# A modulation block behind each input product, a reordered mixer, interleaved attention units and a last expert round that stays on chip

## The chip, the cores and the metric

The kernel runs on one core of one Trainium2 chip. Its time is the device time in microseconds (us) of one execution. The engines are TensorE (PE, with PEld for its weight loads), VectorE (DVE), ScalarE (ACT), GpSimd (POOL) and SyncE (SP); each takes its instructions in the order in which the program lists them for it, and they meet at semaphores. SP, ACT and POOL also issue DMA transfers.

## The reference: two layers for prompt and latent tokens

All arithmetic is fp32. There are 128 prompt tokens and 256 sample tokens, so three tiles of 128, of width D = 1024. Each group of tokens has its own conditioning vector, from which a modulation of 6 x 1024 values per layer is made:

```
mod = silu(cond) @ w_mod[l] + b_mod[l]       # shift, scale, gate for the mixer and for the feed-forward
hn  = rmsnorm(x) * (1 + scale) + shift
layer 0: proj = hn @ w_in                    # 1024 -> x, g (LRU) and b, c, v (short conv), 512 each
         xc = conv4(x);  r, i = sigmoid(block_diag(xc))      # two directions
         log_a = -8 r softplus(-lam);  a = exp(log_a);  h = scan(a, sqrt(1 - a*a) * (i * xc))
         mix = [ (h_fwd + h_bwd) * gelu(g) , b * conv3(c * v) ] @ w_out
         x += gate * mix;   x += gate2 * swiglu(hn2)
layer 1: mix = attention @ w_o               # prompt: own keys; sample: 2-D window, bias, cached context keys
         x += gate * mix
         x += gate2 * sum over the top 2 of 8 experts of  weight * swiglu_e(hn2)
y = rmsnorm(x) * final_g
```

Outputs are y of both groups, the scan's end states, and the new keys and values.

## The kernel before, in words

Tokens lie with features on the partitions (`hn_t`, 8 chunks of 128 x 386 columns: prompt, a gap of two, sample) for products whose weights are stationary, and in tiles of 128 tokens for norms and residuals (`x`).

**Front (layer 0).** `w_mod` of both layers is 24 modulation blocks of 512 columns, 2 MB each, loaded by SP in two units of 1 MB into four slots (`mod_block`, L548). SP's wait `mod_used >= n - 3` lets unit n be loaded when unit n - 4 has been used. PE multiplies a block with `cond` in four groups of 32 rows (L1560), ACT copies the partial sums (L780, `mod_out`), PE adds them up with a small product (`mod_sums`, L1572 and L1576), and ACT takes the sums (`take_sums`, L766 and L769). Blocks that hold gates become rows: ACT copies them to `mod_row`, POOL adds the bias and stores them to `mod_rows` in DRAM (L658, L660), from where ACT loads them as broadcast rows `gate_b` (`gate_in`, L842).

The 36 `items` are the input products, each 8 chunks into one of five PSUM banks: kinds x, c, then 16 small gate products (L1625), v, b, g; x and v are taken from PSUM by DVE, the others by ACT. The 2 MB slabs of `w_in` come in the order x, c, v, b, g (`IN_ORDER`, L540), four modulation blocks' loads behind each slab (`MOD_SPLIT`, L493), and PE works off these four blocks after the fourth product of the kind (`mod_blocks`, L1641). Behind the last gate product ACT runs, for each direction, four Exp, four Tanh and, after DVE, one Sqrt (L880 to L887); DVE makes tanh/(tanh - 1) with a `reciprocal` (L1220 to L1222), multiplies, scans (L1237, L1239).

Then PE computes the output product (`product`, L1650: two slabs, three tiles, 48 matmuls of 512 columns) once all sums are done and taken (L1657 to L1664). ACT, when the gate rows have been stored, loads `gate_b`, and issues nine fills of zeros to `y_rows` (L899), a table in DRAM with 3 x 128 rows for each expert and 128 spare ones: two tiles of each expert and the spare rows. Behind them in ACT's order stands the split of the first SwiGLU weights (`split_high_ffn(0)`, L927); DVE has the other half of that split and then `residual(0)` (L1288).

**Middle.** The SwiGLU and the experts split fp32 values into a high and a low part and add three products for each; ACT makes the high parts, DVE subtracts to get the low ones.

**Attention (layer 1).** `units` are (tile, head) pairs: 16 heads of tile 1, 16 of tile 2 (sample), then 16 of tile 0 (prompt). In step u PE computes the scores of unit u (L1764 to L1769), turns the probabilities of u - 2 (L1535) and multiplies u - 3 with the values (L1794); DVE takes the maximum (L1378) and copies the turned probabilities (L1356), ACT makes the Exp (L1016). After a tile's last head DVE scales the output (`output_scaled`, L1363), PE turns it, DVE takes it to `hn_t` (`output_in`, L1373). When all three are there, PE runs the product with `w_o`, slab by slab (`product(2, ...)`, L1819).

**Experts.** DVE and PE route each token to two experts, and DVE writes a list of rounds (eight, and one more for each further tile of 128 tokens; nine here). Each engine loops over the rounds with `Fori`. In a round of 36 weight units of up to 1 MB, PE gathers and turns 128 tokens (`xg`), and computes the expert; ACT and DVE split unit u + 6 behind unit u (L1025, L1397). At a round's end ACT copies the result to `y_out` (L1078) and POOL stores it to the round's rows of `y_rows` (L697), then gathers the tokens of the next round (L679, L682).

**End.** After the last round POOL collects each token's two rows from `y_rows` with six indirect DMAs (L704), ACT and DVE weight, gate and add them (L1084, L1520 to L1523), then the norm and the scaling by `final_g` (L1528), and ACT issues the stores of y. SP meanwhile loads six more units that nobody reads.

Of the kernel before, what the change touches and what calls it, by code (L numbers as in the profile page):

```python
# [23 lines left out]
F32 = mybir.dt.float32  # L24
F32R = mybir.dt.float32r
I32 = mybir.dt.int32
# [78 lines left out]
LIST_ROW, LIST_N = ROUNDS_MAX, 2 * ROUNDS_MAX  # L105
# [30 lines left out]
def hybrid_step(nc, consts, x_prompt, x_sample, state_lru, cache_k, cache_v, c, c_ctx, norm1_g, norm2_g,  # L136
# [5 lines left out]
    with ctx:  # L142
# [26 lines left out]
        with ExitStack() as first:  # L169
# [6 lines left out]
            fin_b = first.enter_context(nc.sbuf_tensor("fin_b", [P, D], F32))  # L176
        e_lo = [sb(f"e_lo{n}", [P, BLOCK, E_UNIT], F32R) for n in range(2)]
# [23 lines left out]
        def at(off, *dims):  # L201
# [4 lines left out]
            if len(dims) == 3:  # L206
# [60 lines left out]
        got = [e_raw[1][:, 0:3, :].rearrange("p s f -> p (s f)")[:, n * TILES * D:(n + 1) * TILES * D]  # L267
               .rearrange("p (t d) -> p t d", t=TILES) for n in range(2)]
# [26 lines left out]
        over = sb("over", [1, 2 * ROUNDS_MAX + 1], I32)  # L295
# [61 lines left out]
        first_ok, pos_ok, weights_ok = sem("first_result_ok"), sem("pos_ok"), sem("weights_ok")  # L357
# [25 lines left out]
        def last_use(n):  # L383
# [3 lines left out]
            if n < F_OUT:  # L387
                return pj, first_item["xcvbg"[n]] + 4
# [92 lines left out]

        def columns_of(n, t):

            return slice(0, S0) if n == 2 and t == 0 else slice(TOK[t], TOK[t] + P)
# [5 lines left out]
        IN_ORDER = [0, 3, 4, 2, 1]  # L490
        QKV_ORDER = [2, 3, 0, 1, 4, 5]

        MOD_SPLIT = {"x": (4, 8), "c": (8, 12), "v": (12, 16), "b": (16, 20), "g": (20, 24)}  # L493
# [22 lines left out]
        first_item = {}  # L516
        for n, (kind, m, eng) in enumerate(items):
            first_item.setdefault(kind, n)
# [3 lines left out]
        units = [(t, h) for t in (1, 2, 0) for h in range(HEADS)]  # L522
# [12 lines left out]
        def _(sp):  # L535
# [18 lines left out]
            for f in range(5):  # L554
                g = IN_ORDER[f]
                fill(F_IN + f, slab(F_IN + f), win[:, :, g * 512:(g + 1) * 512])
                for b in range(*MOD_SPLIT["xcvbg"[f]]):
                    mod_block(b)
            for f in range(2):
                fill(F_OUT + f, slab(F_OUT + f), w_out[0].rearrange(kview, p=P)[:, :, f * 512:(f + 1) * 512])  # L560
# [69 lines left out]
            for c in range(BLOCK):  # L630
                sp.wait_ge(e_used, rounds * ROUND + (USED_BASE + c - 11))
                unit_fill(0, c)
# [3 lines left out]
        def _(pool):  # L636
# [13 lines left out]
            pool.memset(hn_t[:, :, T_PROMPT:S0], 0.0).then_inc(gap_ok, 1)  # L650

# [24 lines left out]
            rounds = pool.value_load(over[0:1, LIST_N:LIST_N + 1], min_val=EXPERTS, max_val=ROUNDS_MAX)  # L676
# [13 lines left out]
            with pool.Fori(0, rounds) as i:  # L690
# [10 lines left out]
            pool.wait_ge(pos_ok, 1)  # L701
            for t in range(TILES):
                for k in range(2):
                    pool.indirect_dma_start(  # L704
                        out=got[k][:, t, :], out_offset=None, in_=y_rows,
                        in_offset=bass.IndirectOffsetOnAxis(ap=pos_i[:, 3 * k + t:3 * k + t + 1], axis=0),
                    ).then_inc(collected[t], 16)
            for t in range(TILES):
                pool.wait_ge(collected[t], 16 * 2)


        @block.scalar
        def _(act):
# [26 lines left out]
            act.dma_start(x[:, 0, :], x_prompt[0]).then_inc(s_x, 16)  # L740
            act.dma_start(x[:, 1:3, :], x_sample[0].rearrange("(t p) d -> p t d", p=P)).then_inc(s_x, 16)
            act.wait_ge(bdz, 1)
            for d in range(2):
                for g, wt in enumerate((lru_wa, lru_wx)):
                    for b in range(2):

                        dst = bd[64 * b:64 * b + 64, (2 * d + g) * LC:(2 * d + g + 1) * LC, 64 * b:64 * b + 64]
                        src = wt[0, d].rearrange("(c b) i j -> b i c j", b=2)[b]
                        act.dma_start(dst, src).then_inc(s_bd, 16)
            act.dma_start(router[:, :, :], w_router[0].rearrange("(k p) e -> p k e", p=P)).then_inc(s_router, 16)  # L750


            act.wait_ge(cols_ok, 1)
            act.wait_ge(cond_zero, 1)
# [17 lines left out]
            def mod_out(*blocks):  # L772

                for b in blocks:
                    if b >= 2:
                        if b != 12:
                            take_sums(b - 2)
                        act.wait_ge(mod_sum, b - 1)
                    act.wait_ge(mod_used, 2 * b + 2)
                    act.activation(mod_part[:, b % 2, :], ps[:, 6 + b % 2, :], ACT.Copy).then_inc(mod_copied, 1)  # L780
                    if b == 11:
                        take_sums(10)

            def squares(n):

                for t in range(TILES):
# [4 lines left out]
                    if n in (0, 4):  # L791
# [10 lines left out]
            def norm(n):  # L802
# [5 lines left out]
                if n == 4:  # L808
                    return
                act.wait_ge(rms_ok, n + 1)  # L810
                act.activation(xn_tok[:, 1, :], x[:, 1, :], ACT.Copy, scale=stats[:, n, 1:2]).then_inc(xn_act, 1)
                if n == 0:
                    mod_out(0, 1)
# [37 lines left out]
            mods_before = {"c": (4, 5, 6, 7), "gate": (8, 9, 10, 11), "g": (16, 17, 18, 19)}  # L851
            for n, (kind, m, eng) in enumerate(items):
                if eng != "a":
                    continue
                if m == 0 and kind in mods_before:
                    mod_out(*mods_before[kind])
# [1081 lines left out]
```

## Time and profile before

| | us |
|---|---|
| runs before (three) | 1882.77, 1883.53, 1887.25 |
| median | 1883.53 |
| the profiled execution, its own time | 1887.33 |
| its span in the trace | 1885.6 |
| PE busy | 1694.1 (90%) |
| DVE busy | 1122.5 (60%) |
| ACT busy | 923.1 (49%) |
| POOL busy | 75.6 (4%) |

The page divides the span in 40 slices of 47 us and gives for each the busy share of an engine in tenths. These two rows of it show PE, and the mean share of the 16 DMA engines:

```
PE   4897888699999699999859999999999999999991
DMA  9665469343323451500429899999999999999994
```

Slices 0 to 6 are the front, 7 to 13 the SwiGLU, 13 to 19 the attention with its products, 21 to 39 the nine expert rounds. A busy PE is not always at its peak clock; the granted clock is in the rows below as a share of the full one, and a share between 0.5 and 1 is a mean over times at either of its two levels.

### The profile page before, as it was taken

How to read it: one execution, taken by the hardware profiler on the slowest of the kernel's cores; microseconds unless marked ns; L12 is line 12 of the kernel's file. 1: busy time of each engine (PE TensorE's matmuls, PEld its weight loads, DVE VectorE, ACT ScalarE, POOL GpSimd, SP SyncE). 2: the span in 40 equal slices, each digit the busy share in tenths (PEclk: the TensorE clock that was granted, in tenths of full speed). 3: DMA queues.
4: the chain of work that ended last, by engine and by line, in shares of the span. 5: the costliest groups of instructions: out<-in, count | busy, mean ns of one | idle time of the engine just before them, and what ended most of it. 6: DMA issues, size and time to landing. Idle time of an engine off the chain costs nothing.

```text
span 1885.6 us, 21382 instructions
## 1 busy us (share of the span) xinstructions
PE 1694.1 (90%) x7965; PEld 1314.2 (70%) x7965; DVE 1122.5 (60%) x1030; ACT 923.1 (49%) x962; POOL 75.6 (4%) x62
## 2 busy tenths in 40 slices
PE   4897888699999699999859999999999999999991
PEld 2343443588888599875458888888888888878781
DVE  1207401433333562343368898979797979797976
ACT  3033110433322422221227686868686868686864
POOL 1000000000000020000000000000000000000001
PEclk9888889799999899997859999999999999999996
DMA  9665469343323451500429899999999999999994
GB/s 329 246 240 195 180 243 385 103 134 127 102 85 134 98 148 56 206 7 1 151 94 354 304 396 349 396 348 396 347 396 350 396 349 396 349 396 349 396 349 147
DMA packets 253307, 472.76 MB, mean 251 GB/s; under 512 B 32349, under 2 KB 84281, under 8 KB 253257
## 3 DMA queue, kind: packets, MB, share of 16 engines
q1 hardware_dynamic: 230128, 438.33, 64.4%
q10 hardware_dynamic: 19272, 20.56, 3.2%
q0 software_dynamic: 3856, 13.18, 1.9%
q8 instruction: 35, 0.57, 0.1%
q14 instruction: 16, 0.12, 0.0%
HBM read 454.17 MB, written 17.86 MB: 250 GB/s over the span
## 4 chain that ended last, share of the span: by engine, by line
PE 75%; DVE 9%; DMA 5%; ACT 4%; issue 3%; ACTq 2%; POOL 0%; DVEq 0%; SPq 0%; POOLq 0%
PE ps L1872 26%; PE ps L1885 11%; PE ps L1671 10%; PE ps L1635 5%; PE ps L1688 5%; PE ps L1535 4%; PE ps L1727 3%; DMA ring<-in_w_in_dram 3%; DVE e_lo L1397 2%; PE ps L1650 2%; ACT e_hi L1025 2%; PE ps L1742 2%; ACTq L899 2%; PE ps L1794 1%; PE ps L1560 1%
## 5 line engine op out<-in xcount | busy, mean ns | idle before, releaser
L1397 DVE TENSOR_TENSOR e_lo<-e_raw,e_hi 128x2048 fp32r<-128x2048 f32 (+1 forms) x330 | 690.7, 2116 | 117.6 <-ACT e_hi L1025 114.3
L1025 ACT ACTIVATE e_hi<-e_raw 128x2048 fp32r<-128x2048 f32 (+1 forms) x330 | 580.6, 1774 | 127.4 <-PE ps L1872 90.5
L1872 PE MATMUL ps<-e_hi,e_x 128*128 128x512 f32 (+1 forms) x1728 | 511.4, 376 | 7.2 <-DVE e_x L1492 7.2
L1872 PEld LDWEIGHTS ps<-e_hi,e_x 128*128 128x128 f32 x1728 | 316.6, 189 | 66.9 <-issue 10.9
L1872 PE MATMUL ps<-e_lo,e_x 128*128 128x512 f32 (+1 forms) x864 | 321.9, 373 | 0.0
L1885 PE MATMUL ps<-e_hi,e_h 128*128 128x512 f32 x792 | 221.7, 391 | 0.0
L1872 PEld LDWEIGHTS ps<-e_lo,e_x 128*128 128x128 f32 x864 | 163.4, 189 | 27.1
L1671 PE MATMUL ps<-split,hi_x 128*128 128x512 f32 (+1 forms) x576 | 172.3, 384 | 4.8 <-DVE lo_x L1284 4.8
L1885 PEld LDWEIGHTS ps<-e_hi,e_h 128*128 128x128 f32 x792 | 147.5, 188 | 29.6
L1885 PE MATMUL ps<-e_lo,e_h 128*128 128x512 f32 x396 | 122.1, 390 | 0.0
L1635 PE MATMUL ps<-hn_t,ring 128*128 128x386 f32 x320 | 113.9, 518 | 8.8 <-DMA ring<-in_w_in_dram 8.8
L1671 PEld LDWEIGHTS ps<-split,hi_x 128*128 128x128 f32 x576 | 104.1, 191 | 24.4 <-issue 5.2
L1671 PE MATMUL ps<-split,lo_x 128*128 128x512 f32 (+1 forms) x288 | 109.0, 378 | 0.0
L1635 PEld LDWEIGHTS ps<-hn_t,ring 128*128 128x128 f32 x320 | 64.1, 203 | 54.6 <-issue 14.5
L1273 DVE TENSOR_TENSOR split<-ring,split 128x1024 fp32r<-128x1024 f32 (+1 forms) x48 | 52.1, 1131 | 78.6 <-ACT split L907 78.6
L1885 PEld LDWEIGHTS ps<-e_lo,e_h 128*128 128x128 f32 x396 | 74.4, 188 | 15.6
L1688 PE MATMUL ps<-extra_split,h_split 128*128 128x512 f32 x264 | 78.6, 397 | 0.7 <-DVE h_split L1310 0.7
L1560 PE MATMUL ps<-ring,work 128*32 128x512 f32 x288 | 48.0, 767 | 27.4 <-DMA ring<-in_w_mod_dram 17.6
L936 ACT ACTIVATE work<-ps 128x256 f32<-128x256 f32 (+1 forms) x36 | 13.2, 366 | 112.9 <-PE ps L1671 112.9
L1071 ACT ACTIVATE e_h<-ps 128x512 fp32r<-128x512 f32 (+1 forms) x54 | 30.5, 564 | 70.0 <-PE ps L1535 70.0
L1299 DVE TENSOR_TENSOR work<-work,ps 128x256 f32<-128x256 f32 (+1 forms) x36 | 14.3, 398 | 84.6 <-ACT work L936 84.5
L907 ACT ACTIVATE split<-ring 128x1024 fp32r<-128x1024 f32 (+1 forms) x48 | 43.3, 977 | 42.8 <-issue 42.8
(248 smaller groups left out, 1857.2 us busy)
## 6 DMA issues: line engine op xcount, KB each, us to landing
e_raw<-in_moe_w_gate_dram SPq DMA_DIRECT2D x94, 1024.0 KB, 10.6
e_raw<-in_moe_w_up_dram SPq DMA_DIRECT2D x92, 1024.0 KB, 11.1
e_raw<-in_moe_w_down_dram SPq DMA_DIRECT2D x90, 1024.0 KB, 11.0
ring<-in_w_mod_dram SPq DMA_DIRECT2D x36, 1024.0 KB, 9.9
mod_extra<-in_w_mod_dram SPq DMA_DIRECT2D x12, 1024.0 KB, 13.1
ring<-in_w_qkv_dram SPq DMA_DIRECT2D x6, 2048.0 KB, 8.8
ring<-in_w_in_dram SPq DMA_DIRECT2D x5, 2048.0 KB, 16.7
ring<-in_ffn_w_gate_dram SPq DMA_DIRECT2D x10, 1024.0 KB, 8.0
```

Source lines behind the costliest of these rows:

```text
L907: act.activation(high, raw, ACT.Copy).then_inc(hi_ok, 1)
L1025: act.activation(high_part(c), raw(c), ACT.Copy).then_inc(hi_ok, 1)
L1273: dve.tensor_tensor(low, raw, high.bitcast(F32), ALU.subtract).then_inc(lo_ok, 1)
L1397: dve.tensor_tensor(low_part(c), raw(c), high_part(c).bitcast(F32), ALU.subtract).then_inc(lo_ok, 1)
L1535: return pe.transpose(dst, src, ident[0:src.shape[0], 0:src.shape[0]])
L1560: ins = pe.matmul(ps[32 * k:32 * k + 32, 6 + b % 2, :], cond[:, n % 2 * 4 + k, :], mod_unit(n)[:, k, :], start=(n % 2 == 0), stop=(n % 2 = ...
L1635: ins = pe.matmul(ps[:, n % PB, 0:W], slab(F_IN + f)[:, k, m * P:(m + 1) * P], hn_t[:, k, :], start=(k == 0), stop=(k == KC - 1))
L1671: ins = pe.matmul(ps[:, 0, 0:2 * w], xt(c_), split[:, j % 2, part, c_, 0:2 * w], start=(c_ == 0 and n == 0), stop=(c_ == KC - 1 and n == 2))
L1688: ins = pe.matmul(ps[:, 2 + 2 * k + hf, :], h_split[:, part, f, :], wt[:, f, hf * 512:(hf + 1) * 512], start=(j == 0 and f == 0 and i == 0 ...
L1727: ins = pe.matmul(ps[:, n % 6, 0:W], qk_split(n, part)[:, k, :], tokens[:, k, :], start=(k == 0 and i == 0), stop=(k == KC - 1 and i == 2))
L1872: ins = pe.matmul(out, e_x[:, xt, ci, :], wt[:, kk, :], start=(ci == 0 and m == 0), stop=(ci == KC - 1 and m == 2))
L1885: ins = pe.matmul(ps[:, 2 + hf, :], e_h[:, part, f, :], wt[:, ff, hf * 512:(hf + 1) * 512], start=(j == 0 and f == 0 and m == 0), stop=(j ...
```

## The change

- **Loads at the start.** SP doesn't wait for the vectors; it issues two modulation blocks, the tokens (before on ACT's queue), two more blocks, then slabs and blocks interleaved. The block-diagonal and router loads move from ACT's queue to POOL's. ACT loads the table of Silu ahead of its first use.
- **Front.** The kinds' order is x (4), c (1), the 16 gates, c (3), b (4), v (4), g (4). One modulation block follows each of the 20 input products, the column sums of a block follow the next product. ACT's decays and roots of the scan stand between these products.
- **Scan.** sqrt(1 - a*a) is made from tanh(log_a) * (1 + a*a) with the sign turned in the root's scale; no reciprocal.
- **Output product.** DVE finishes y by chunks of 128 (`y_ok` counts eight), the product takes the short-conv chunks first; the last block's sums and the turning of the states stand behind its first tile.
- **Zero fills.** The last expert has all three of its tiles zeroed (its first tile too).
- **Attention.** Prompt unit h stands behind sample unit h for h = 0 to 13, the last two behind sample unit 15. The product with `w_o` begins with tile 1, and the third output is turned behind it.
- **Last round.** The loops run one round less, and the last is written out behind them, without the splits and gathers for a next one. Its result is not stored: DVE computes which row the last round has (seven small operations before the list is ready); POOL makes, for each tile, a 128 x 128 matrix with a token's weight at its place in that round, PE turns these, and after the round multiplies them with `y_out` (ACT and DVE copy a half each). POOL collects the other results by tile during the last round, scales, adds, gates and adds them to x. DVE adds the last round's part, and the final norm goes by tile. SP stores y, and doesn't load six units ahead.

The core of the diff:

```diff
-        for g, (kind, eng) in enumerate((("x", "d"), ("c", "a"), ("gate", "a"), ("v", "d"), ("b", "a"), ("g", "a"))):
-            for m in range(16 if kind == "gate" else 4):
-                items.append((kind, m, eng))
+        for kind, eng, of in (("x", "d", range(4)), ("c", "a", range(1)), ("gate", "a", range(16)), ("c", "a", range(1, 4)),
+                              ("b", "a", range(4)), ("v", "d", range(4)), ("g", "a", range(4))):
+            items += [(kind, m, eng) for m in of]
...
-            sp.wait_ge(s_vec, 16 * 13)
-            for b in range(4):
+            for b in range(2):
+                mod_block(b)
+            sp.dma_start(x[:, 0, :], x_prompt[0]).then_inc(s_x, 16)
+            sp.dma_start(x[:, 1:3, :], x_sample[0].rearrange("(t p) d -> p t d", p=P)).then_inc(s_x, 16)
+            for b in range(2, 4):
                 mod_block(b)
...
-                if m == 3:
-                    mod_blocks(*MOD_SPLIT[kind])
+                if n:
+                    mod_sums(mod_with[n] - 1)
+                mod_block(mod_with[n])
...
-                ordered(dve.tensor_scalar(tmp, gr[d], -1.0, None, ALU.add))
-                ordered(dve.reciprocal(tmp, tmp))
-                dve.scalar_tensor_tensor(out=gr[d], in0=gr[d], scalar=2.0, in1=tmp,
-                                         op0=ALU.mult, op1=ALU.mult).then_inc(m_ok, 1)
+                ordered(dve.tensor_tensor(tmp, dec, dec, ALU.mult))
+                dve.scalar_tensor_tensor(out=gr[d], in0=tmp, scalar=1.0, in1=gr[d],
+                                         op0=ALU.add, op1=ALU.mult).then_inc(m_ok, 1)
...
+                        if (f, t) == (0, 0):
+                            pe.wait_ge(y_ok, i + 1)
...
+                    if (f, t) == (0, 0):
+                        mod_sums(MOD_BLOCKS - 1)
+                        pe.wait_ge(st_ok, 2)
+                        pe.wait_ge(mod_copied, MOD_BLOCKS)
+                        turn(ps[0:8, 7, 0:P], st8).then_inc(st_t, 1)
...
-            busy = [y_rows[(e * TILES + 1) * P:(e + 1) * TILES * P, :] for e in range(EXPERTS)]
+            busy = [y_rows[(e * TILES + (e < EXPERTS - 1)) * P:(e + 1) * TILES * P, :] for e in range(EXPERTS)]
...
-        units = [(t, h) for t in (1, 2, 0) for h in range(HEADS)]
+        PROMPT_AFTER = [*range(14), 15, 15]
+        units = []
+        for n in range(2 * HEADS):
+            units.append((1 + n // HEADS, n % HEADS))
+            for h in range(HEADS):
+                if PROMPT_AFTER[h] == n:
+                    units.append((0, h))
...
+            pe.wait_ge(o_ok, 2)
+            mixed(0, 1)
             turn_output(2)
+            mixed(0, 0)
             pe.wait_ge(o_ok, 3)
-            product(2, F_O, hn_t, lambda t, f: 3 * f + t)
+            mixed(0, 2).then_inc(ring_free[slot_of(F_O)], 1)
+            for t in range(TILES):
+                mixed(1, t).then_inc(out_ps, 1)
...
             for t in range(TILES):
+                a, b = got[:, 0, :], got[:, 1, :]
...
                 pool.wait_ge(collected[t], 16 * 2)
+                for k, v in enumerate((a, b)):
+                    ordered(pool.tensor_scalar(v, v, w12[:, k, t:t + 1], None, ALU.mult))
+                ordered(pool.tensor_tensor(a, a, b, ALU.add))
+                ordered(pool.tensor_tensor(a, a, gate_b[:, min(t, 1), :], ALU.mult))
+                pool.tensor_tensor(x[:, t, :], x[:, t, :], a, ALU.add).then_inc(summed, 1)
+                pool.wait_ge(summed, t + 1)
...
+            with dve.Fori(0, last) as i:
+                one_round(i, False)
+            one_round(last, True)
...
+            def last_added(t):
+
+                dve.wait_ge(fin_ps, t + 1)
+                dve.wait_ge(summed, t + 1)
+                b = ps[:, last_bank(t):last_bank(t) + 2, :].rearrange("p a b -> p (a b)")
+                ordered(dve.tensor_tensor(b, b, gate_b[:, min(t, 1), :], ALU.mult))
+                dve.tensor_tensor(x[:, t, :], x[:, t, :], b, ALU.add).then_inc(res_ok, 1)
...
+            for t in range(TILES):
+                for hf in range(2):
+                    ins = pe.matmul(ps[:, last_bank(t) + hf, :], last_turned[:, t * P:(t + 1) * P],
+                                    y_out[:, hf * 512:(hf + 1) * 512], start=True, stop=True)
+                ins.then_inc(fin_ps, 1)
```

## Rows read from the trace of the kernel before

**Rows 1.** Sums by stretch: length, busy (count) by engine, PE clock, DMA share, GB/s.
```profile
core 0: us, PE busy (x) PEld busy (x) DVE busy (x) ACT busy (x) POOL busy (x), PEclk, DMA share, GB/s
0.00:43.48 43.48, 19.52 (x122) 8.99 (x123) 7.82 (x26) 15.00 (x32) 5.87 (x12) 0.94 0.93 324
43.48:141.50 98.02, 87.67 (x329) 42.18 (x330) 15.38 (x42) 20.52 (x35) 3.43 (x3) 0.85 0.68 248
141.50:279.82 138.32, 111.29 (x458) 54.00 (x457) 57.06 (x44) 32.41 (x52) 7.25 (x6) 0.84 0.56 202
279.82:349.80 69.98, 46.84 (x121) 23.19 (x121) 18.53 (x31) 15.87 (x24) 3.53 (x5) 0.84 0.95 337
986.60:1848.94 862.34, 848.82 (x4050) 707.25 (x4050) 739.01 (x447) 639.65 (x480) 31.84 (x25) 1.00 0.99 364
1848.94:1885.60 36.66, 0.01 (x1) 0.00 (x0) 22.11 (x18) 13.12 (x16) 6.27 (x7) 0.57 0.39 143
```

**Rows 2.** Timeline of PE, front: start, length, line, names, count, idle before.
```profile
43.48 23.28 PE L1635 MATMUL ps<-hn_t,ring 128*128 128x386 f32 x64 [3.71 <-DMA ring<-in_w_in_dram]
66.69 2.78 PE L1560 MATMUL ps<-ring,work 128*32 128x512 f32 x24
...
95.28 0.95 PE L1576 MATMUL ps<-k_sb,work 128*128 128x2 f32 x8
96.08 15.83 PE L1635 MATMUL ps<-hn_t,ring 128*128 128x386 f32 x48
...
131.65 10.00 PE L1625 MATMUL ps<-work 128*128 128x386 f32 x30
...
279.82 41.44 PE L1650 MATMUL ps<-ring,xn 128*128 128x512 f32 x96 [0.52 <-ACT gate_b L766]
```

**Rows 3.** Timeline of SP's queue, its first issue.
```profile
7.68 2.19 SPq L548 DMA_DIRECT2D ring<-in_w_mod_dram  x3
```

**Rows 4.** Timeline of DVE, one of the scan's two reciprocals.
```profile
148.92 9.80 DVE L1221 RECIPROCAL work<-work 128x1544 f32<-128x1544 f32 x1
```

**Rows 5.** Timeline of ACT: the zero fills that it issues, and what follows.
```profile
288.39 33.21 ACTq L899 DMA_DIRECT2D y_rows<-route  x9
...
322.55 3.90 ACT L907 ACTIVATE split<-ring 128x1024 fp32r<-128x1024 f32 x4 [42.83 <-issue]
```

**Rows 6.** Timeline of PE, attention: two sample units, two prompt units, turning, product.
```profile
781.96 0.65 PE L1764 MATMUL ps<-work,k_sb 128*128 128x256 f32 x2
...
784.39 0.65 PE L1764 MATMUL ps<-work,k_sb 128*128 128x256 f32 x2
...
856.08 0.49 PE L1769 MATMUL ps<-work 64*128 64x128 f32 x2
...
856.93 0.49 PE L1769 MATMUL ps<-work 64*128 64x128 f32 x2
...
859.36 1.04 PE L1535 MATMUL ps<-k_sb,xn 128*128 128x128 f32 x8
...
878.75 44.23 PE L1650 MATMUL ps<-ring,hn_t 128*128 128x512 f32 x96 [1.32 <-DVE hn_t L1373]
```

**Rows 7.** Timelines of POOL and of DVE, where an operation of each met.
```profile
678.97 13.43 POOL L671 TENSOR_TENSOR work<-work,k_sb 128x6144 f32<-128x6144 f32 x1 [395.27 <-DMA work<-in_rpb_dram]
...
679.08 14.40 DVE L1329 TENSOR_TENSOR extra_split<-ring,extra_split 128x1024 fp32r<-128x1024 f32 x1 [3.38 <-ACT extra_split L961]
```

**Rows 8.** Timelines of DVE and of POOL, start of the ninth expert round.
```profile
1761.47 6.69 DVE L1397 TENSOR_TENSOR e_lo<-e_raw,e_hi 128x2048 fp32r<-128x2048 f32 x3 [1.03 <-ACT e_hi L1025]
...
1764.85 1.16 POOL L679 COPY idx_now<-idx_all 128x1 uint32 x1 [7.22 <-issue]
```

**Rows 9.** Timelines of PE and of DVE, end of the kernel.
```profile
1848.33 0.61 PE L1885 MATMUL ps<-e_hi,e_h 128*128 128x512 f32 x2
...
1864.48 1.28 DVE L1520 SCALAR_TENSOR_TENSOR e_raw<-e_raw,route 128x1024 f32<-128x1024 f32 x1 [8.36 <-ACT e_raw L1084]
...
1878.65 3.68 DVE L1528 SCALAR_TENSOR_TENSOR xn<-x,stats,fin_b 128x1024 f32<-128x1024 f32 x3
```

**Rows 10.** Timeline of DVE, a small operation of the routing.
```profile
972.24 0.14 DVE L1465 TENSOR_SCALAR over<-work 1x1 int32<-1x1 f32 x1
```

More of the change, by code:

```diff
@@ L689, in _ @@
             pool.sem_inc(y_free, 1)
-            with pool.Fori(0, rounds) as i:
+            pool.wait_ge(last_ok, 1)
+            pool.wait_ge(weights_ok, 1)
+            for t in range(TILES):
+                for k in range(2):
+                    ordered(pool.tensor_scalar((last_hot[t], got[:, 0, 0:P])[k], k_sb[:, C_IOTA + P:C_IOTA + 2 * P],
+                                               last_at[:, 3 * k + t:3 * k + t + 1], w12[:, k, t:t + 1],
+                                               ALU.is_equal, ALU.mult))
+                ordered(pool.tensor_tensor(last_hot[t], last_hot[t], got[:, 0, 0:P], ALU.add))
+            pool.sem_inc(last_hot_ok, 1)
+            with pool.Fori(0, last) as i:
                 row = pool.value_load(over[0:1, bass.ds(i + LIST_ROW, 1)], min_val=0, max_val=EXPERTS * P * TILES - P)
@@ L739, in _ @@
                 act.dma_start(dst, src).then_inc(s_vec, 16)
[L740 to L750, printed above, removed]
+            act.wait_ge(cond_zero, 1)
+            act.wait_ge(zero_ok, 1)
+            act.activation(small[0:1, 24:25], zeros[0:1, 0:1], ACT.Silu)
             act.wait_ge(cols_ok, 1)
-            act.wait_ge(cond_zero, 1)
             act.activation(cond[:, :, 0], cols[:, COL["c_ctx"]:COL["c_ctx"] + 8], ACT.Silu).then_inc(cond_ok, 1)
@@ L890, in _, with decays @@
-            mod_out(20, 21, 22, 23)
-            take_sums(22)
-            take_sums(23)
+            def decays(d):
+                if d:
+                    act.wait_ge(mix_ok, 1)
+                act.wait_ge(ev_a, ev_n[item_n["gate", 15]][1])
+                for ch in range(LC):
+                    act.activation(dec[:, ch, :], gr[d][:, ch, :], ACT.Exp,
+                                   scale=lamk[:, d * LC + ch:d * LC + ch + 1])
+                for ch in range(LC):
+                    ins = act.activation(gr[d][:, ch, :], gr[d][:, ch, :], ACT.Tanh,
+                                         scale=lamk[:, d * LC + ch:d * LC + ch + 1])
+                ins.then_inc(tanh_ok, 1)
@@ L1496, in _, with one_round @@
             turned_in(1)
[L1497 removed]
+            def one_round(i, is_last):
                 for u in range(ROUND):
@@ L1891, in _, with one_round @@
             turn_gathered(16)
-            rounds = pe.value_load(over[0:1, LIST_N:LIST_N + 1], min_val=EXPERTS, max_val=ROUNDS_MAX)
-            with pe.Fori(0, rounds) as i:
+            last = pe.value_load(over[0:1, LIST_LAST:LIST_LAST + 1], min_val=EXPERTS - 1, max_val=ROUNDS_MAX - 1)
+            def one_round(i, is_last):
                 pe.wait_ge(xgt_d, i + 1)
```

399 lines of the change are left out of this document (222 added, 177 removed).

## The prediction

> **What bounds the kernel now.** I read the sums of each stretch first, then TensorE's (PE's) order of work in the stretches that the change touches, then who makes it wait. In the expert rounds PE is busy 848.82 of 862.34 us and in nothing there does the change shorten its work [rows 1]; the same holds for the SwiGLU. The time that can go lies in four other places. From 43.48 to 279.82 PE is busy 87.67 + 111.29 of 236.34 us while the transfers run at 248 and 202 GB/s, against 324 ahead of them and 364 in the rounds [rows 1]: the modulation blocks come four at a time behind each group of input products, two of them have their weights, and the other two and the next 2 MB slab are fetched while PE stands (and the clock that it is granted drops, 0.85 and 0.84). The scan adds another wait, with two reciprocals of 9.80 us on VectorE (DVE) [rows 4]. From 279.82 on the output product takes 41.44 us, but the SwiGLU starts only 70 us after it: ScalarE's (ACT's) queue issues nine zero fills for 33.21 us and splits the first weights at 322.55 behind them [rows 5]. In the attention a sample unit takes 2.43 us of PE, a prompt unit 0.85 at best [rows 6]. And after the last PE instruction there are 36.66 us in which PE is idle [rows 1, 9].
>
> **Start of the front.** Today SP issues its first weights at 7.68 us, after the vectors [rows 3], and the first input product starts at 43.48, waiting for its slab [rows 2]: 35.8 us for four modulation blocks, the tokens and the slab. The change issues the same bytes in nearly the same order from about 1 us on, so the first product starts at about 37. Bounds: no gain, if the vector rows (which open the chain to the norm) are held up as long behind the big loads, and 7.7 at most. I take 6.5.
>
> **Items of the front.** Each of the 20 input products now carries one block. From rows [rows 2]: product 15.83/3 = 5.28 us; block, four matrix groups in two halves, 2 x 2.78/3 = 1.85; column sums of the block before, 0.95. That makes 8.08 an item, 161.6 for 20, less one sum, plus 16 gate products at 10.00/30 x 2 = 0.67 (10.7), plus 2.2 that the first products take longer (23.28 against 4 x 5.28). Sum 173.5; the output product starts at 210.5 instead of 279.82, 69.3 earlier. What must hide: four items need 10.5 MB (four blocks and a slab) in 32.3 us, 325 GB/s. The first 43 us had 324 at 0.93 busy, the rounds 364 [rows 1], so I cost waits at nothing, from the nearer rows; at the 248 GB/s of the next stretch each four items would wait 10 us, 50 in all. A unit is fetched when the fourth before it is used, two items ahead, 16 us.
>
> ACT and DVE fit under an item: the copies and sums are below 3 us, and the decays of each direction (which waited for the reciprocals) now stand between items with 8 us each. The scan loses its two reciprocals and two small operations and gains a product; DVE was busy only 57.06 of 138.32 us [rows 1, 4] and the branch inputs v, which wait for it, come seven items (56 us) after the gates, so this alone is worth nothing more; were that cover gone the new chain would cost some 20 us. The eight block-diagonal loads and the router's go from ACT's queue to POOL's, past its bias rows; they are wanted at the gates, 40 us after the first product.
>
> **What is late next: the zero fills.** The last block's sums are today done just before the output product; ACT's copy ends as the product begins at 279.82 [rows 2]. In the change they stand behind its first tile: 41.44/6 = 6.9, plus 0.95, plus the copy of 0.6, so gate rows, their store and the fills start 8.4 us later against the product. The last expert's first tile is now zeroed too: 17 half megabytes took 33.21 [rows 5], an eighteenth 1.95. ACT splits the first SwiGLU weights only behind them, DVE adds the residual only behind that. So the SwiGLU follows the product 10.4 us later than now; its start moves by 69.3 - 10.4 = 58.9. Bounds of this loss: 0, if the fills go faster without other loads beside them, and 15.
>
> **Attention.** From the sample unit that starts at 781.96 to the product at 878.75 is 96.8 us [rows 6]. Between sample units a prompt unit's wait for DVE and ACT has 2.43 us of other PE work over it. Then 28 x 2.43 + 16 x 0.85 = 81.6, a drain of 2.4, two output turnings of 1.04 and four DVE interruptions (scaling and taking the outputs) at about 0.4 (an estimate: a 1.2 us operation [rows 9] against a unit that leaves DVE half idle): 87.7, so 9.1 less. The product can start at once on finished tiles; with the third turning inside it takes 41.44 + 1.04 instead of 44.23 [rows 2, 6], 1.8 less. Against it I set 0.7 for units that find their probabilities late. Gain 10.2; bounds 4 and 13.
>
> **Routing.** Seven small DVE operations ahead of the list at 0.2 us (one took 0.14 [rows 10], plus its wait): 1.4 us later. The nine POOL operations for the one-hot rows are 128 wide, and I cost them at nothing: they run in the first round.
>
> **The end.** Today it is 36.66 us from PE's last instruction. Now: half of y_out on each of ACT and DVE, 0.7; two products of 41.44/48 = 0.86 for the first tile, 1.7; then DVE is the bound: two operations of 1.25 a tile (7.5), one of 1.23 [rows 9] and about 0.9 of round trip for the root a tile (6.4); then 3.3 to the end, as from 1882.33 to 1885.6 today. Sum 19.6, 17.1 less. In exchange POOL scales, adds and gates the other results during the last round. Its 128x6144 addition took 13.43 us, and a DVE subtraction issued beside it 14.40, where twice its width takes 2.2 [rows 7, 8]: POOL and such a DVE operation exclude each other. Nine additions or products of two tensors are 9 x 13.43/6 = 20.1 us, six scalings 0 to 13.4 (not shown; half of that taken), together 27. DVE is 739.01 of 862.34 busy over nine rounds [rows 1], 13.7 us idle a round, and spares six splits (13) at the end of the last. A POOL copy that had waited got in between two back-to-back splits (1764.85 [rows 8]), so the two alternate. Of 27 us some 20 fall where splits are due; idle time takes 12 of them, and I charge PE 6. Bounds 0 and 34. Behind such a split stand the next product with the hidden rows and the next split, and PE waits for both. Gain 17.1 - 6 = 11.1.
>
> The Trainium skill (SBUF — State Buffer, "Who interferes with whom") states that a VectorE instruction with two SBUF inputs and a GpSimd one that reads SBUF take a shared port as an exclusive lock for the whole instruction. This trace agrees (14.40 beside 13.43). By that rule alone, with nothing absorbed, the charge would be the whole POOL time: the second rival.
>
> **Sum.** 58.9 + 10.2 + 11.1 - 1.4 = 78.8, from the profiled execution's own 1887.33 (span 1885.6): 1808.5. The median of the runs is 3.8 lower, 1883.53: 1804.7. I say **1805**, by itself 1794 to 1815.
>
> **Rivals.** (a) POOL's whole time comes out at PE: 27 instead of 6, and up to 34: 1826 (1833). For it: the 14.40 us row, and DVE is 86% busy; against it: idle time, the spared splits and pauses for gathers between tiles. (b) The fills hide, since the first SwiGLU weights are in before them: 1805 - 10 = 1795. For it: DMA was 0.95 busy in that stretch [rows 1], which later has less in it; against it: each fill blocks ACT's queue by itself. (c) The front goes at the transfers' pace, halfway to the 50 us: 1830. For it: 325 GB/s needed and 324 seen; against: 364 in the rounds. (d) Slower than before: the look-ahead of four units fails, each block waits for its own fetch. An item then needs the landing time, some 13 us instead of 8.08 (6 MB from 7.68 on took long too [rows 3]): 20 x 5 = 100, 1905. It decides from 3.9 us of wait an item, 218 GB/s. For it: the 202 GB/s of today; against it: there PE, and not the queue, held the loads back. (e) The last expert's result does not save its way because POOL's sums end after PE: with 27 us of POOL, gathers of some 8 us a tile and a DVE split ahead of every operation, they end near the round's end; it would give back at most 11: 1816, inside the range.
>
> **Chances.** Forecast with (e) 0.62, (a) 0.13, (b) 0.12, (c) 0.10, (d) 0.03. A difference under 0.3% (5.7 us) can't be told from none here; only a mix of (a), (c) and a lost gain at the start would end there, 0.01. Faster 0.96, slower 0.03. The range that leaves out (d) and the far ends of (a) to (c) is 1788 to 1829.
>
> **What would show it.** Right: PE without gaps of over 1 us from about 37 to 250 us; the output product starting near 210 and the SwiGLU near 291, with ACT's fills between; no PE gap ahead of the attention's product; about 20 us from PE's last expert instruction to the end; splits of 4 us or more beside POOL's operations in the last round. Wrong: gaps ahead of modulation blocks with a DMA as releaser (c, d); a last round over 10 us longer than the others (a); the SwiGLU within 72 us of the product's start (b).

## The result and the profile after

The changed kernel takes 1857.82 us (median of 4 runs, 1852.98 to 1867.71) against 1883.15 of the kernel before: a ratio of 0.987, 95% interval 0.982 to 0.992. The prediction was 1805, with a range from 1788 to 1829. The time falls by 25 us (1.3%, clear of the scatter of the runs), where 79 were forecast.

The profiled execution took 1861.15 us, its span is 1859.5. First the windows of the changed kernel, cut at the same events as [rows 1] (columns as there; the last three are the granted clock of TensorE (PE), the DMA share and GB/s):

```profile
0.00:43.86 43.86, 19.69 (x123) 10.74 (x123) 6.21 (x21) 12.87 (x27) 11.82 (x21) 0.88 1.00 348
43.86:215.94 172.08, 172.08 (x783) 88.45 (x783) 54.62 (x95) 52.03 (x89) 10.04 (x9) 0.99 0.86 308
215.94:292.68 76.74, 47.77 (x124) 23.10 (x124) 18.78 (x32) 17.50 (x27) 3.52 (x5) 0.83 0.83 288
292.68:719.90 427.22, 401.27 (x2046) 347.03 (x2046) 166.12 (x205) 132.49 (x202) 13.43 (x1) 0.97 0.33 100
719.90:862.50 142.60, 142.56 (x568) 110.11 (x569) 48.26 (x102) 28.02 (x94) 0.00 (x0) 0.61 0.18 67
862.50:904.90 42.40, 42.32 (x106) 18.96 (x105) 7.97 (x13) 2.30 (x4) 0.00 (x0) 1.00 0.00 0
904.90:971.20 66.30, 36.51 (x170) 35.23 (x170) 43.50 (x112) 23.88 (x28) 10.19 (x5) 0.58 0.46 166
971.20:1840.60 869.40, 851.36 (x4045) 708.08 (x4045) 749.09 (x442) 632.56 (x476) 98.80 (x51) 0.99 0.96 357
1840.60:1859.50 18.90, 5.39 (x12) 2.20 (x12) 12.41 (x16) 4.43 (x10) 0.00 (x0) 0.76 0.21 83
```

Set beside the kernel before, stage by stage (us):

| stage | before | predicted | after | difference predicted | measured |
|---|---|---|---|---|---|
| to the first input product | 43.5 | 37.0 | 43.9 | -6.5 | +0.4 |
| items of the front | 236.3 | 173.5 | 172.1 | -62.8 | -64.3 |
| output product, to the SwiGLU | 70.0 | 80.4 | 76.7 | +10.4 | +6.8 |
| SwiGLU, to the third unit's scores | 427.9 | 427.9 | 427.2 | 0 | -0.7 |
| attention units | 101.1 | 92.7 | **142.6** | -8.4 | **+41.6** |
| product with w_o | 44.2 | 42.4 | 42.4 | -1.8 | -1.8 |
| routing | 63.6 | 65.0 | 66.3 | +1.4 | +2.7 |
| expert rounds | 862.3 | 868.3 | 869.4 | +6.0 | +7.1 |
| end | 36.7 | 19.6 | 18.9 | -17.1 | -17.8 |

Seven of nine stages are within 4 us of the forecast. Two are not: the start, where 6.5 us were not gained, and the attention, which is 41.6 us longer instead of 8.4 shorter. Its PE is busy 142.56 of 142.60 us, at a granted clock of 0.61: the work is there without a pause, and most of it runs at half speed. The windows of that stage alone:

```profile
700.00:716.80 16.80, 16.80 (x143) 16.80 (x143) 4.18 (x4) 2.88 (x5) 0.00 (x0) 1.00 0.00 1
716.80:722.00 5.20, 3.60 (x15) 2.28 (x15) 0.76 (x2) 2.90 (x6) 0.00 (x0) 0.88 0.69 247
722.00:829.40 107.40, 107.40 (x358) 81.89 (x358) 33.48 (x76) 20.33 (x70) 0.00 (x0) 0.50 0.22 81
833.40:862.50 29.10, 29.07 (x193) 23.70 (x193) 14.77 (x26) 7.39 (x22) 0.00 (x0) 1.00 0.01 1
```

Up to the third unit's scores the clock is 1.00 (2.4 GHz). It falls within 1.1 us of their start at 719.90 (1.00 up to 720.5, 0.50 from 721), stays at 0.50 (1.2 GHz) through unbroken work up to 833.40, at least 111 us, and is 1.00 from there on. The timeline has what happened at both ends, and the rows that answer to [rows 2, 3, 5, 6, 8, 9] (start, length, engine, line, operation; in brackets the idle time ahead of it and what ended it):

```profile
0.90 1.55 SPq L570 DMA_DIRECT2D ring<-in_w_mod_dram  x3
...
6.77 0.53 SPq L575 DMA_DIRECT2D x<-in_x_sample_dram  x1
...
13.88 0.58 PE L1624 MATMUL ps<-k_sb,vec_rows 116*128 116x116 f32 x2 [13.88 <-DMA vec_rows<-in_b_mod_dram]
...
23.26 1.06 ACT L841 ACTIVATE xn<-x 128x1024 f32<-128x1024 f32 x1 [8.13 <-DMA x<-in_x_sample_dram]
...
43.86 7.12 PE L1716 MATMUL ps<-hn_t,ring 128*128 128x386 f32 x16 [1.35 <-DVE hn_t L1203]
...
230.05 32.54 ACTq L946 DMA_DIRECT2D y_rows<-route  x9
...
265.45 3.90 ACT L954 ACTIVATE split<-ring 128x1024 fp32r<-128x1024 f32 x4 [40.80 <-issue]
...
717.92 0.38 PE L1847 MATMUL ps<-work 64*128 64x128 f32 x2
719.90 0.70 PE L1842 MATMUL ps<-work,k_sb 128*128 128x256 f32 x2 [1.60 <-ACT mod_extra L1063]
...
724.92 1.17 PE L1842 MATMUL ps<-work,k_sb 128*128 128x256 f32 x2
...
730.91 1.17 PE L1842 MATMUL ps<-work,k_sb 128*128 128x256 f32 x2
...
829.40 1.91 PE L1624 MATMUL ps<-k_sb,xn 128*128 128x128 f32 x8
...
834.57 0.65 PE L1842 MATMUL ps<-work,k_sb 128*128 128x256 f32 x2
...
1772.34 12.71 DVE L1452 TENSOR_TENSOR e_lo<-e_raw,e_hi 128x2048 fp32r<-128x2048 f32 x4
...
1840.71 0.69 DVE L1590 COPY y_out<-ps 128x512 f32<-128x512 f32 x1 [6.30 <-PE ps L1980]
```

From the top: SP issues its first weights at 0.90 instead of 7.68 [rows 3], but the vectors turn only at 13.88 and the tokens, issued at 6.77 behind 4 MB of modulation weights, are squared from 23.26, so the first product starts at 43.86. ScalarE's (ACT's) nine fills take 32.54 us, and the split of the first SwiGLU weights comes behind them at 265.45. At 719.90 PE has been idle for 1.60 us; the next pair of a sample and a prompt unit starts at 724.92 and takes 5.99 us, where 2.43 + 0.85 was forecast [rows 6]. At 829.40 the prompt units' output is turned, eight matmuls in a row, and at 834.57 a sample unit's first group is back at 0.65 us. In the last round four of VectorE's (DVE's) splits follow one another from 1772.34 on: the first two, which meet a POOL operation, take 3.90 and 4.50 us, the two behind them 2.2 each. The end begins with y_out at 1840.71.

### The profile page after: what moved, and what is told of

It is laid out like the page before. It is cut to its first block, busy times and chain, and to the rows that moved or that the text cites. A ratio compares the mean times of both kernels' runs of the same rounds, so it can differ in the third digit from the quotient of the medians.

```text
span 1859.5 us, 21379 instructions
## 1 busy us (share of the span) xinstructions
PE 1718.9 (92%) x7972; PEld 1343.9 (72%) x7972; DVE 1107.0 (60%) x1035; ACT 906.1 (49%) x954; POOL 147.8 (8%) x92
## 4 chain that ended last, share of the span: by engine, by line
PE 80%; DVE 8%; issue 4%; ACT 4%; ACTq 2%; DMA 1%; SPq 0%; POOL 0%; DVEq 0%; POOLq 0%
PE ps L1967 25%; PE ps L1980 10%; PE ps L1749 10%; PE ps L1716 6%; PE ps L1766 5%; PE ps L1624 5%; DVE e_lo L1452 3%; PE ps L1805 3%; PE ps L1903 2%; PE ps L1649 2%; ACT e_hi L1072 2%; PE ps L1820 2%; PE ps L1871 2%; ACTq L946 2%; PE ps L1844 2%
## 5 line engine op out<-in xcount | busy, mean ns | idle before, releaser
L1072 ACT ACTIVATE e_hi<-e_raw 128x2048 fp32r<-128x2048 f32 (+1 forms) x324 | 569.2, 1771 | 130.3 <-PE ps L1967 91.5
L1716 PEld LDWEIGHTS ps<-hn_t,ring 128*128 128x128 f32 x320 | 59.9, 192 | 55.5 <-issue 17.2
L1063 ACT ACTIVATE mod_extra<-ps,work 128x384 f32<-128x384 f32 (+1 forms) x48 | 24.5, 510 | 112.2 <-DVE work L1430 112.2
L1430 DVE TENSOR_REDUCE work<-ps 128x1 f32<-128x384 f32 (+1 forms) x48 | 22.4, 469 | 89.2 <-PE ps L1845 81.1
```

Source lines behind the costliest of these rows:

```text
L1072: act.activation(high_part(c), raw(c), ACT.Copy).then_inc(hi_ok, 1)
L1716: ins = pe.matmul(ps[:, n % PB, 0:W], slab(f)[:, k, m * P:(m + 1) * P], hn_t[:, k, :], start=(k == 0), stop=(k == KC - 1))
```

## The experiments

The theory after this reading: the mixture of units is sound, and what costs 50 us is the clock, which the pause of 1.60 us brought down. It arises because the second unit is now a prompt unit, with 0.38 us of scores where a sample unit has some 1.5: too little for PE to do while ACT makes the first unit's probabilities. Rivals: short prompt units between sample units lower the clock by themselves; or the time is lost somewhere else in the change.

**The attention as before.** The attention's units, and the product with w_o behind them, put back in the old order; everything else of the change stays.

```diff
-        PROMPT_AFTER = [*range(14), 15, 15]
+        units = [(t, h) for t in (1, 2, 0) for h in range(HEADS)]
...
```

> The changed kernel with only the attention put back: sample units, sample units, prompt units, and the old product with w_o. Theory A (the order of the units costs PE its clock: 142.6 us of attention at a granted 0.61, against 101.05 at 0.93 before): attention back to 101 us and the product to 44, so 1857.8 - 39.7 = 1818 us. Rival B (the clock is lost for another reason, such as what the shorter front does to PE before, and would be lost in any order): attention stays above 135 us, 1850 to 1860 us.

1817.39 us (ratio 0.965, 0.964 to 0.967). So the new attention costs 40 us net, and the rest of the change gives 66. Its last units, in the windows:

```profile
805.00:816.56 11.56, 8.52 (x34) 6.58 (x33) 5.33 (x13) 1.69 (x8) 0.00 (x0) 0.50 0.01 2
```

Here the clock falls as it did before the change, only in the prompt units at the end: it is 1.00 up to 802.7 and 0.50 from 803. The window begins behind the fall, and so do its 3.0 us of pauses. Ahead of the fall PE had paused for 0.58 us (up to 797.36) and 0.22 us (up to 801.25) only, in a stretch of prompt units without sample units between them. So a pause of 1.60 us is not what every fall needs; what lets the clock go there was not tried.

**Mixture without the pause, in two ways.** In the first the prompt units start after the fifth sample unit, so that the second unit is a sample unit again. In the second the order is the changed kernel's, and two matmuls that nobody reads stand in the pause.

```diff
-        PROMPT_AFTER = [*range(14), 15, 15]
+        PROMPT_AFTER = [*range(4, 20)]
```

> The changed kernel with the first prompt unit behind the fourth-next sample unit: prompt unit h behind sample unit h + 4 for all 16. Theory A1 (the clock falls because PE stands 1.6 us ahead of the third unit, since the second is a short prompt unit; once low it doesn't come back in this mixture): the start is as before the change, without that gap, so the clock stays full: attention about 95 us, 1857.8 - 47 = 1811 us. Rival A2 (the mixture of sample and prompt units by itself loses the clock, wherever it starts): four pairs later the clock falls all the same, attention 135 to 142 us, 1850 to 1858 us.

```diff
+                if u == 2:
+                    for n in range(2):
+                        pe.matmul(ps[:, 7, :], ident, bias[:, 8 * n:8 * n + 8, :]..., start=True, stop=True)
                 if u < n_units:
                     scores(u)
```

> The changed kernel with two more products of 512 columns (0.86 us each, nobody reads them) ahead of the third unit's scores, where PE stood 1.6 us. A1: PE has no gap at the start, clock stays full, attention about 95 us, 1811 us. A2: the clock falls at the first pairs, attention 140 us, 1856 us.

1808.56 us (0.960, 0.959 to 0.962) and 1810.81 (0.961, 0.960 to 0.963). The window of the first from its third unit's scores to the product:

```profile
717.42:808.88 91.46, 91.39 (x565) 72.76 (x565) 46.20 (x103) 28.16 (x94) 0.00 (x0) 1.00 0.29 105
```

And of the second, with the filler ahead of them in its timeline:

```profile
720.60:812.96 92.36, 92.26 (x570) 73.22 (x569) 46.15 (x102) 27.88 (x94) 0.00 (x0) 1.00 0.28 104
```

```profile
718.84 1.98 PE L1890 MATMUL ps<-work,k_sb 128*128 128x512 f32 x4
720.66 0.59 PE L1842 MATMUL ps<-work,k_sb 128*128 128x256 f32 x2
```

Both run the whole mixture at 1.00: 91.5 and 92.4 us, where 92.7 was forecast. With the filler the order of the units is the changed kernel's to the last one; 1.98 us of useless work in the pause saves 47 us. So the pause is what costs the clock here, and that the mixture by itself lowers it is out. In the first kernel PE still waits 0.34 us at that place, and the clock holds.

**Does the clock come back by itself?** One prompt unit stays second, the next eight units are sample units, and the mixture begins only after them.

```diff
+        PROMPT_AFTER = [0, *range(8, 23)]
```

> One prompt unit stays second in the order, so PE's idle 1.60 us ahead of the third unit's scores stays; the next eight units are sample units, and the other fifteen prompt units lie between samples only from the ninth sample unit on. Theory G (the gap fells the granted clock whatever follows, sample units alone bring it back after about 17 us as they did at 816 to 833.6 us, and the mixture then keeps it): the clock shows 0.5 from about 720 to 738 us, price about 9 us against the 1808.6 us of the order that starts prompt units after the fifth sample unit: 1818 us. Theory M (after the gap the clock stays down to the end of the prompt units, whatever lies between): 1845 to 1858 us. Theory N (the gap does nothing unless the mixture follows at once): 1810 us, granted clock 1.00 all through.

1876.96 us (0.996, 0.995 to 0.998). None of the three theories had this; M is the nearest in kind, and it is 19 us above M's upper end, since this order keeps PE longer in the slow stretch. Its timeline and windows:

```profile
722.33 0.70 PE L1842 MATMUL ps<-work,k_sb 128*128 128x256 f32 x2 [1.60 <-ACT mod_extra L1063]
...
863.32 1.92 PE L1624 MATMUL ps<-k_sb,xn 128*128 128x128 f32 x8
...
868.20 0.65 PE L1842 MATMUL ps<-work,k_sb 128*128 128x256 f32 x2
```

```profile
724.00:756.00 32.00, 32.00 (x106) 24.19 (x104) 8.56 (x16) 5.37 (x16) 0.00 (x0) 0.50 0.76 277
756.00:863.32 107.32, 107.32 (x360) 82.30 (x359) 32.84 (x74) 19.62 (x68) 0.00 (x0) 0.50 0.00 1
```

After the pause the clock is 0.50 through 32 us of sample units alone, and through all 139 us from 724 to 863.32. So my reading that sample units had brought it back in the changed kernel (they ran from 816 to 833 there) was wrong. What stood ahead of the return both times, and also at 823.51 in the kernel without POOL's sums below, is the turning of the prompt's output: eight 128x128 matmuls in a row.

**A burst.** The changed kernel, its pause left in, with eight more such turnings ahead of the ninth unit.

```diff
+                if u == 8:
+                    for n in range(8):
+                        turn(ps[:, 7, n % 4 * P:(n % 4 + 1) * P], bias[:, 2 * n:2 * n + 2, :]...)
```

> The changed kernel with its gap of 1.60 us left in, and eight more turnings of 128x128 (their result is read by nobody) put on PE ahead of the ninth unit's scores, some 24 us after the gap. Theory B (once the clock is down, the stream of attention units doesn't bring it back, sample units or mixture; a run of eight turnings without a pause does, as the turning of the prompt's outputs did at 829.4, 823.5 and 863.3 us, each 1.5 to 4 us ahead of the return to 1.00): the clock shows 0.5 from about 720 to 748 us and 1.00 from there on; 1858 less about 37 = 1820 us. Rival T (the return has another cause, the burst only costs its 1.9 us): 0.5 to about 835 us, 1858 to 1862 us.

1809.56 us (0.961, 0.959 to 0.964):

```profile
716.32 0.70 PE L1842 MATMUL ps<-work,k_sb 128*128 128x256 f32 x2 [1.60 <-ACT mod_extra L1063]
...
732.87 1.91 PE L1624 MATMUL ps<-k_sb,work 128*128 128x128 f32 x8
...
737.95 0.65 PE L1842 MATMUL ps<-work,k_sb 128*128 128x256 f32 x2
```

```profile
718.00:732.87 14.87, 14.87 (x52) 11.51 (x53) 5.09 (x12) 3.39 (x12) 0.00 (x0) 0.50 1.07 384
735.00:816.80 81.80, 81.77 (x510) 65.23 (x509) 41.50 (x90) 24.33 (x80) 0.00 (x0) 1.00 0.08 29
```

The fall is there behind the same 1.60 us; the burst starts at 732.87, and the rest of the mixture runs at 1.00. Theory B holds: the clock is 0.50 up to 733.8 and 1.00 from 734.8, the end of the burst. The size was missed on the good side (1820 was expected): the burst came 16.6 us after the pause and not 24, and the stages ahead of the attention were 3.6 us shorter in this execution.

**POOL's sums.** The changed kernel without them, and later the same on a kernel that keeps its clock (the last of the next group).

```diff
-                for k, v in enumerate((a, b)):
-                    ordered(pool.tensor_scalar(v, v, w12[:, k, t:t + 1], None, ALU.mult))
...
-                pool.tensor_tensor(x[:, t, :], x[:, t, :], a, ALU.add).then_inc(summed, 1)
+                pool.sem_inc(summed, 1)
```

> The changed kernel without POOL's fifteen operations on the collected results (their part is left out of y; the gathers stay). Theory P (POOL's operations hold up DVE's splits in the last round, and PE with them): the rounds take 862 us as before instead of 869.4, so 1857.8 - 7 to 9 = 1850 us. Rival Q (the last round is longer because it is written out, by its instructions): rounds still 869 us, 1857 us.

1855.02 us (1844.67 to 1858.24): the runs of this kernel lie 13.6 us apart, those of the changed kernel 14.7, and the comparison of the times decides nothing. The traces do: from the first product of the rounds to the copy of y_out it is 861.4 us here (962.85 to 1824.26) and 869.5 in the changed kernel (971.24 to 1840.71), as P has it.

> The three edits (prompt units from the fifth sample unit, zero fills inside SwiGLU, tokens first; 1789.3 us) with POOL's 15 operations of the last round left out, so that the sums over the experts are missing from the output. Theory P (VectorE's splits of the last round are slowed by POOL, 869.4 us of rounds against 862.3 before): rounds 861 to 862, routing 1 us shorter, 1780 us. Rival Q (the last round is longer for another reason, its gathers or its order): 1788 us.

1779.0 us (0.944, 0.943 to 0.946), 10.3 below the same kernel with the sums; its rounds take 861.6 us against 869.3. P holds. The other 2.6 us are in no stage of the traces, whose spans differ by 7.9. The first and the last of POOL's operations on the first tile in the changed kernel, and one of DVE's splits in this last kernel without sums:

```profile
1760.27 6.72 POOL L761 TENSOR_SCALAR got<-got,route 128x1024 f32<-128x1024 f32 x2 [6.75 <-DMA got<-y_rows,pos_i]
...
1774.15 4.34 POOL L764 TENSOR_TENSOR x<-x,got 128x1024 f32<-128x1024 f32 x1
```

```profile
1728.31 2.28 DVE L1452 TENSOR_TENSOR e_lo<-e_raw,e_hi 128x2048 fp32r<-128x2048 f32 x1
```

A split takes 2.28 us alone, and 3.90 and 4.50 beside POOL (the first two of the four from 1772.34; POOL's operation ends at 1778.49), as the prediction named it for a sign. POOL's fifteen operations take 53.3 us (18.0, 19.6 and 15.7 by tile), twice the 27 that I reckoned. With them DVE's busy time in the rounds is 17.8 us longer (749.16 us against 731.39), and 7.7 come out in the rounds' length. The rule cited in the prediction (the Trainium skill, SBUF — State Buffer, "Who interferes with whom") is borne out in the splits' length.

Moving the six scalings from POOL to ACT, on the kernel with the three edits below:

```diff
-                for k, v in enumerate((a, b)):
-                    ordered(pool.tensor_scalar(v, v, w12[:, k, t:t + 1], None, ALU.mult))
+                pool.wait_ge(scaled, t + 1)
...
```

> The three edits (1789.3 us), and the six scalings by the router's weights done by ScalarE (1.06 us each) instead of POOL (3.0 to 4.2 us each). Theory P: POOL works 41 instead of 62 us beside VectorE's splits, so a third of the 8 us comes back: 1786 to 1787 us. Rival Q: 1789 us; and if ScalarE's wait for a gather holds up its own splits, 1790 to 1795 us.

1788.36 us (0.949, 0.947 to 0.951): no difference from 1789.29 that can be told. POOL's operations take 40.5 us, as reckoned, but DVE now waits for ACT, where it had no such wait before:

```profile
1748.79 0.69 DVE L1581 TENSOR_TENSOR k_sb<-k_sb,ps 128x512 f32<-128x512 f32 x1 [6.31 <-ACT k_sb L1119]
```

**The front's two other steps.** Base for all is the kernel with prompt units from the fifth sample unit (1808.56). First the zero fills are issued one a step inside the SwiGLU, then the tokens are issued ahead of the modulation weights, then both.

```diff
+                    if k == 1 and j < len(zero_dsts):
...
+                        zero_fill(zero_dsts[j])
```

> Prompt units start after the fifth sample unit (1808.6 us alone), and the nine zero fills are issued one per step inside the SwiGLU stage, after the second tile's h_split, where ScalarE is idle 5.17 us a step. Theory F (the fills are what is late after the output product, as the prediction's step said): the split of the first slab and the residual come when the output product ends, about 258.7 instead of 271, SwiGLU starts 11 to 12 us earlier, nothing is lost later: 1797 us. Rival R (the stage then waits on the gates' rows or on the slab's own transfer, which shares the queues): under 4 us gained, 1805 to 1808. Rival S (each issue of 3.6 us holds up ScalarE in a step): 9 steps lose 1 to 3 us each, 1806 to 1820.

> Prompt units start after the fifth sample unit (1808.6 us alone), and SP issues the two token transfers ahead of the first two modulation blocks instead of behind them. Theory T (the start of the first product at 43.9 is held by the tokens, which landed at 23.3 behind 4.2 MB of modulation weights, and by ScalarE taking the first sums only after its squares): tokens land by about 9 to 12 us, the first product starts at 38 to 39, 1803 us. Rival X (the modulation weights' transfers set the pace: they move back by what the tokens take): the first product starts at 43 to 45 and the time is 1808 to 1809.

> The three edits together: prompt units from the fifth sample unit, fills inside SwiGLU, tokens first. By theories F and T: 1808.6 - 11.5 - 5 = 1792 us. If only F holds: 1797; if only T: 1803.

Fills later: 1789.64 us (0.950, 0.949 to 0.952), F in kind and larger than expected, 19 instead of 11.5. ACT's and PE's timeline show why:

```profile
231.00 3.90 ACT L955 ACTIVATE split<-ring 128x1024 fp32r<-128x1024 f32 x4 [5.94 <-issue]
248.01 1.06 ACT L841 ACTIVATE mod_extra<-x 128x1024 f32<-128x1024 f32 x1 [13.11 <-DVE x L1225]
...
254.80 1.06 ACT L841 ACTIVATE mod_extra<-x 128x1024 f32<-128x1024 f32 x1 [5.65 <-DVE x L1225]
...
261.67 1.06 ACT L841 ACTIVATE mod_extra<-x 128x1024 f32<-128x1024 f32 x1 [5.72 <-DVE x L1225]
...
293.76 0.67 ACTq L945 DMA_DIRECT2D y_rows<-route  x1
```

```profile
216.36 7.13 PE L1737 MATMUL ps<-ring,xn 128*128 128x512 f32 x16
...
275.56 1.19 PE L1754 MATMUL ps<-split,hi_x 128*128 128x512 f32 x2 [4.79 <-DVE lo_x L1341]
```

The split is done at 234.9 instead of 269.4, so the residual follows the product tile by tile (ACT's squares of the three tiles at 248, 255 and 262) and is not merely started at its end. The SwiGLU starts 59.2 us after the start of the output product instead of 76.7. Rival S is out as well: issued one a step, a fill holds ACT's queue for 0.54 to 0.67 us, where nine in a row had held it for 32.54, 3.6 each. So most of those 32.54 us is no cost of the issuing itself; what held the queue was not tried (the DMA share was 1.05 from 230 to 262 in the changed kernel).

Tokens first: 1804.34 us (0.958, 0.957 to 0.960), T in kind, a little short of it (38 to 39 and 1803 were expected): ACT squares them from 13.23, and the first product starts at 40.23.

```profile
13.23 1.04 ACT L841 ACTIVATE xn<-x 128x1024 f32<-128x1024 f32 x1
```

```profile
40.23 5.43 PE L1716 MATMUL ps<-hn_t,ring 128*128 128x386 f32 x16 [1.78 <-DVE hn_t L1203]
```

With both edits the first product starts no earlier, and now it waits for its own slab of weights:

```profile
40.32 8.42 PE L1721 MATMUL ps<-hn_t,ring 128*128 128x386 f32 x16 [3.09 <-DMA ring<-in_w_in_dram]
```

Both: 1789.29 us (0.950, 0.948 to 0.951), where 1792 was expected by the theories and 1785.4 by the sum of the two measured gains. Against fills alone that is no difference that can be told, though in the profiled executions the span is 2.6 us shorter. It is 5% under the kernel before; of the kernels that leave nothing out none is shorter by a difference that can be told.

## Why the prediction was wrong

- **The step that failed** is the attention's: "28 x 2.43 + 16 x 0.85 = 81.6". Both durations are rows at a granted clock of 1.00, and the sum took it for granted, without a reason, that the clock stays there. The counting was right: with the clock held the units take 92.4 us, 8.7 less than before, forecast 8.4. But I gave the order's first units no look of their own. "Between sample units a prompt unit's wait for DVE and ACT has 2.43 us of other PE work over it" does not hold for the second unit, with only one sample unit ahead of it. The 0.7 us that I set for late probabilities was 1.6 in one piece, and through the clock it cost 50 us: 142.6 us of units instead of 92.4. The kernel before had shown that the clock can fall in this stage: a prompt unit's scores took 0.49 us at 856.08 [rows 6] and 0.79 from 864.45 on, where the clock is 0.50. A sum over this stage needed the clock's fall as a rival, and there was none.

```profile
862.99 0.43 PE L1794 MATMUL ps<-work 128*128 128x64 f32 x2 [0.22 <-DVE work L1356]
...
864.45 0.79 PE L1769 MATMUL ps<-work 64*128 64x128 f32 x2
```

- **Start of the front**: 6.5 us forecast, none gained. It is the lower bound I had named, but with another holder: the tokens behind the weights, shown by tokens first (3.6 to 4.2 us back). The other 3 us were not to be had: the DMA engines were already at a share of 0.93 over the first 43.48 us [rows 1], so the same bytes at a share of 1.00 take 40.4 (an estimate from these two figures), and 40.2 and 40.3 are the starts of the first product in the two kernels with tokens first.
- **Items**: right. 172.1 us against 173.5, PE busy throughout, the products' transfers at 308 GB/s; rivals (c) and (d) are out.
- **Zero fills**: right in kind, 6.8 later instead of 10.4 (the nine took 32.54 us, where 33.21 + 1.95 were reckoned); rival (b) is out. What I did not see is that they cost 17.5 us and not 10, since the residual could go beside the product.
- **Routing**: 2.7 for 1.4; why was not tried.
- **POOL beside DVE**: 7.1 for 6 (7.7 by the run without sums), from two wrong parts: POOL works 53 us and not 27, and more of it is absorbed. That 7.1 lies so near to 6 is luck. Rival (a), with all of POOL's time at PE, is out; so is (e), since the last sum ends at 1834.9, ahead of the end of the last expert's products (the copy of y_out waits for them until 1840.71).
- **The end**: 17.8 for 17.1.

With the pause filled the changed kernel takes 1810.81 us, inside the range of the forecast itself (1794 to 1815): one term of the sum carries the error. The other eight stages miss by 2.8 us together, in part because errors cancel: 6.9 too long at the start, 5.1 too short in the items and the zero fills.

## What to carry to other kernels

When the order of units changes, walk through the first units one by one: the look-ahead that covers a wait in the middle is not there yet at the start. Where PE's clock can fall, price a new pause by the stretch that follows it and not by its length: 1.6 us here cost 50, and 2 us of filler gave 47 back. And when a queue's issues are "hidden", ask what could have started earlier without them.

## What the runs showed of the hardware

- After a pause of 1.60 us the granted clock stayed at 0.50 for at least 111 us (139 in another order) although PE's rows show it busy without a break. The Trainium skill (TensorE: Matmul & The Clock Gate, "HAM oscillation — how this bites in real kernels") describes a kernel in which PE's waits for data drop its clock, so that the next piece of work starts at the low one, and the clock goes down and up again with every piece. A fall behind a pause agrees with the trace here; a return with work alone does not.
- Eight 128x128 turnings in a row (1.9 us) stood ahead of each return inside the units, which came 1.5 to 4 us after they began: three times as part of the kernel, once put in for it. The same eight between pauses of 1.67 and 1.32 us, at 875.47 in the kernel before, brought no return: the clock was 0.50 up to 884. What in the units' matmuls keeps the clock down was not tried.
- A pause of 0.34 us at the same place did not bring it down. Among prompt units alone the clock fell behind pauses of 0.57 and 0.22 us (at 859.09 and 862.99 in the kernel before, the fall between 863 and 864), so the length of a pause doesn't tell by itself.
- POOL's addition or product of two 128x1024 tensors, each in a tile of its own, takes up to 4.3 us beside DVE's splits; a split that meets one takes 3.90 to 4.50 us instead of 2.28.
- Nine zero fills issued in a row held ACT's queue for 3.6 us each; issued one at a time, for 0.54 to 0.67.
